# w_ada by blocks of output columns, with q and k of the first three chunks per block, in a hybrid layer on eight cores

## The diff under test

w_ada's shift and scale columns are laid out on the host in eight blocks of 2 x 128 output columns, so that each block of 1 MB gives shift and scale of 128 features at once. The q and k columns come as a tensor of their own, loaded from the start beside w_ada. The first three chunks of x are transposed unmodulated into hT; VectorE modulates feature block k of all three in place as soon as block k of w_ada is through, and TensorE then adds that block's part to q and k of the three chunks, in six banks; w_ada's products run two blocks ahead on TensorE. The first rows' product is turned round: the float32 weights are now the 128x128 stationary side, with two columns moving, and its sum over the feature dimension is a product with ones. Seven of the eight casts of the q and k weights move from VectorE to ScalarE. The other w_in groups are laid out in contiguous rows. In the loop the product of z with its factors is made in two halves of 512 columns, and q of the next chunk waits for the first half only, k for the second. Some loads and small steps (wo, sq, xs, rs, rt) are placed later.

```diff
+        s4, U, qk0 = sb("s4", [128, 4, NB]), sb("U", [128, 8]), sb("q0k0", [128, 8])
...
         pq0, pq1, p2, p3 = pq[:, 0:512], pq[:, 512:1024], pr[:, 0:512], pr[:, 512:1024]
         p4, p5, p6, p7 = p4[:], p56[:, 0:512], p56[:, 512:1024], p7[:]
-        b_qk = lambda c: (pr[:], pq[:], pr[:])[c] if c < N0 else pq[:]
-        b_v = lambda c: (p5, p6, p5)[c] if c < N0 else p5
+        b_qk = lambda c: (pr[:], pq[:], p56[:])[c] if c < N0 else pq[:]
+        b_v = lambda c: (p2, pq0, p5)[c] if c < N0 else p5
...
             front(0)
 
-            e.wait_ge(s_["pe_ada"], 3)
             front(1)
-            e.wait_ge(s_["pe_ada"], 5)
             front(2)
-            e.wait_ge(s_["pe_ada"], 6)
             for k in range(8):
-                load(wq_stage[k], win_d[k * 128:(k + 1) * 128, O_RQ:O_RQ + 1024], f"wq{k}")
+                load(wq_stage[k], wqk_d[k * 128:(k + 1) * 128, :], f"wq{k}")
+            front(3)
             load(cmask[:], cmask_d[:, :], "c1")
             load(wsTf[:], wsT_d[:, :], "c1")
             load(lngB[:], lng_d[:, :], "c2")
-            front(3)
+            e.wait_ge(d_["w_gv"], 32)
             front(4)
+            qk_transpose(2)
+            e.wait_ge(d_["w_gg"], 32)
             front(5)
-            front(6)
-            front(7)
-            e.wait_ge(s_["dve_s4"], 3)
-            load(s4b[:], s4[1:2, :], "s4")
-            e.wait_ge(d_["w_gg"], 32)
+            e.wait_ge(d_["w_gu"], 32)
             for k in range(4):
-                if k == 2:
...
-            def wload(dst, src, c0, width, sem):
-                for kk in range(2):
-                    e.dma_start(out=dst[:, kk * 4:(kk + 1) * 4, c0:c0 + width],
-                                in_=src[kk * 512:(kk + 1) * 512, c0:c0 + width].rearrange("(k p) c -> p k c", p=128)
-                                ).then_inc(d_[sem], 16)
-
-            for k in range(8):
+            def wada(k):
                 if k >= 4:
                     e.wait_ge(s_["pe_ada"], k - 3)
-                e.dma_start(out=wa_stage[k % 4], in_=wada_d[k * 128:(k + 1) * 128, 0:2048]).then_inc(d_[f"wa{k % 4}"], 16)
+                e.dma_start(out=wa_stage[k % 4], in_=wada_d[k * 128:(k + 1) * 128, :]).then_inc(d_[f"wa{k % 4}"], 16)
+
+            def wload(group, sem):
+                for kk in range(2):
+                    e.dma_start(out=w_in[:, group, kk * 4:(kk + 1) * 4, :].rearrange("p k c -> p (k c)"),
+                                in_=win_d[group * 128:(group + 1) * 128, kk * 2048:(kk + 1) * 2048]).then_inc(d_[sem], 16)
...
-            for c in range(N0):
-                rs(c)
+            wada(0)
+            wada(1)
             e.wait_ge(s_["dve_r0"], 1)
             e.tensor_tensor(out=rstd0[:], in0=r0t[:], in1=neghalf[:, 0:NB], op=ALU.pow).then_inc(s_["pool_r0"], 1)
-
-            e.wait_ge(d_["wq4"], 16)
-            wload(w_in, win_d, O_RV, 512, "w_rv")
-            wload(w_in, win_d, O_GV, 512, "w_gv")
-            wload(w_in, win_d, O_RG, 512, "w_rg")
-            wload(w_in, win_d, O_GG, 512, "w_gg")
-            wload(w_in, win_d, O_GU, 512, "w_gu")
+            rs(0)
+            wada(2)
+            rs(1)
+            wada(3)
+            rs(2)
+            for k in range(4, 8):
+                wada(k)
+            e.wait_ge(d_["wq5"], 16)
+            wload(O_RV, "w_rv")
+            wload(O_GV, "w_gv")
+            wload(O_RG, "w_rg")
+            wload(O_GG, "w_gg")
+            wload(O_GU, "w_gu")
             e.wait_ge(s_["pe_ada"], 8)
             for kk in range(2):
-                e.dma_start(out=gate_stage[:, kk * 4096:(kk + 1) * 4096].rearrange("p (k c) -> p k c", k=4),
-                            in_=wada_d[kk * 512:(kk + 1) * 512, 2048:3072].rearrange("(k p) c -> p k c", p=128)).then_inc(d_["gate"], 16)
-
+                e.dma_start(out=gate_stage[:, kk * 4096:(kk + 1) * 4096], in_=wgate_d[:, kk * 4096:(kk + 1) * 4096]).then_inc(d_["gate"], 16)
             e.dma_start(out=w_out[:, 0:4, :], in_=wout_d[0:512, :].rearrange("(k p) c -> p k c", p=128)).then_inc(d_["w_o"], 16)
+            rot(0)
             rs(3)
...
+            rot(1)
+            rot(2)
+            lnr_(0)
+            gnr_(0)
             e.wait_ge(d_["c2"], 16)
-            rot(0)
-            rs(5)
-            rot(1)
-            lnr_(0)
-            rot(2)
-            gnr_(0)
             ln(0)
             lnr_(1)
...
-            def project(ps, c, col0, sem):
-                if c < XT:
-                    e.wait_ge(s_["dve_hT"], c + 1)
+            def project(ps, c, group, sem):
+                if c < N0:
+                    e.wait_ge(s_["dve_hm"], 8)
+                elif c < XT:
+                    e.wait_ge(s_["dve_hT"], c - N0 + 1)
                 else:
-                    e.wait_ge(s_["act_hT"], c + 1)
+                    e.wait_ge(s_["act_hT"], c - N0 + 1)
                 for k in range(8):
-                    ins = e.matmul(ps, lhsT=hT[c % 3][:, k, :], rhs=w_in[:, k, col0:col0 + 512], start=(k == 0), stop=(k == 7))
+                    ins = e.matmul(ps, lhsT=hT[c % 3][:, k, :], rhs=w_in[:, group, k, :], start=(k == 0), stop=(k == 7))
                 if sem is not None:
                     ins.then_inc(s_[sem], 1)
 
             def qk_(c):
+                if c > LO:
+                    e.wait_ge(s_["dve_zt"], 2 * (c - LO) - 1)
                 project(b_qk(c)[:, 0:512], c, O_RQ, None)
+                if c > LO:
+                    e.wait_ge(s_["dve_zt"], 2 * (c - LO))
...
+            def ada(k):
+                e.wait_ge(d_[f"wa{k % 4}"], 16 * (k // 4 + 1))
+                if k > 0:
+                    e.wait_ge(s_["dve_gs"], 2 * k)
+                for t in range(2):
+                    for kk in range(8):
+                        ins = e.matmul(p4[:, t * 16 + 2 * k:t * 16 + 2 * k + 2], lhsT=wa_stage[k % 4][:, kk * 256 + t * 128:kk * 256 + (t + 1) * 128],
+                                       rhs=cTb[:, kk, :], start=(t == 0 and kk == 0), stop=(t == 1 and kk == 7))
+                ins.then_inc(s_["pe_ada"], 1)
+
+            def first_qk(k):
+                e.wait_ge(s_["dve_hm"], k + 1)
+                if k < 7:
+                    e.wait_ge(s_["act_cast"], k + 1)
+                else:
+                    e.wait_ge(s_["dve_cast"], 1)
+                for c in range(N0):
+                    for half in range(2):
+                        ins = e.matmul(b_qk(c)[:, half * 512:(half + 1) * 512], lhsT=hT[c][:, k, :], rhs=w_in[:, O_RQ + half, k, :],
+                                       start=(k == 0), stop=(k == 7))
+                    if k == 7:
+                        ins.then_inc(s_["pe_k"], 1)
+
             def first_q0k0(k):
                 e.wait_ge(d_[f"wq{k}"], 16)
-                for half in range(2):
-                    ins = e.matmul(pq[0:NB, half * 512:(half + 1) * 512], lhsT=Lq[:, k, :], rhs=wq_stage[k][:, half * 512:(half + 1) * 512],
-                                   start=(k == 0), stop=(k == 7))
+                e.wait_ge(s_["dve_lq"], k + 1)
+                for j in range(8):
+                    ins = e.matmul(p7[:, 2 * j:2 * j + 2], lhsT=wq_stage[k][:, j * 128:(j + 1) * 128], rhs=Lq[:, k, :],
+                                   start=(k == 0 and j == 0), stop=(k == 7 and j == 7))
                 ins.then_inc(s_["pe_q0"], 1)
 
+            e.wait_ge(s_["dve_s0"], 1)
+            e.wait_ge(s_["dve_ones"], 1)
+            e.matmul(p5[:, 0:NB], lhsT=ones_f[:], rhs=sqs[:], start=True, stop=True).then_inc(s_["pe_s0"], 1)
             e.wait_ge(s_["act_c"], 1)
+            ada(0)
+            x_transpose(0)
+            ada(1)
+            x_transpose(1)
+            x_transpose(2)
+            e.wait_ge(s_["dve_r0"], 1)
             for k in range(8):
-                e.wait_ge(d_[f"wa{k % 4}"], 16 * (k // 4 + 1))
-                for j in range(16):
-                    ins = e.matmul(p6[:, j * 2:(j + 1) * 2], lhsT=wa_stage[k % 4][:, j * 128:(j + 1) * 128], rhs=cTb[:, k, :],
-                                   start=(k == 0 and j == 0), stop=(k == 7 and j == 15))
-                ins.then_inc(s_["pe_ada"], 1)
-                if k == 3:
-                    e.wait_ge(s_["dve_s0"], 1)
-                    e.wait_ge(s_["dve_ones"], 1)
-                    e.matmul(p5[:, 0:NB], lhsT=ones_f[:], rhs=sqs[:], start=True, stop=True).then_inc(s_["pe_s0"], 1)
-            x_transpose(0)
-            e.wait_ge(s_["dve_lq"], 2)
-            for k in range(8):
+                if k + 2 < 8:
+                    ada(k + 2)
+                first_qk(k)
                 first_q0k0(k)
-                if k in (1, 3):
-                    e.wait_ge(s_["dve_hT"], k // 2 + 1)
-                    x_transpose(k // 2 + 1)
-
-            e.wait_ge(s_["dve_cast"], 8)
-            qk_(0)
-            e.wait_ge(s_["dve_q0"], 1)
-            qk_(1)
+
+            e.wait_ge(s_["dve_s4"], 1)
+            e.matmul(p7[:, 16:24], lhsT=ones_f[:], rhs=qk0[:], start=True, stop=True).then_inc(s_["pe_s4"], 1)
```

(172 more changed lines are left out.)

20 lines of the change are left out of this document (4 added, 16 removed).

## The computation

```python
mod = einsum('bd,de->be', silu(c), w_ada) + b_ada
shift, scale, gate = split(mod, 3, axis=-1)
h = rmsnorm(x, g_pre) * (1.0 + scale[:, None, :]) + shift[:, None, :]
proj = einsum('bsd,de->bse', h, w_in)
gu, gv, gg, rq, rk, rv, rg = split(proj, PROJ_SPLITS, axis=-1)   # 7 groups of 512 columns
y_gmlp = gmlp_branch(gu, gv, gg, gmlp_ln_g, gmlp_ws, gmlp_bs)    # u * (tril(W_s) LN(v) + b) * silu(gate), chunks of 128
y_ret = retention_branch(rq, rk, rv, rg, positions, ret_gn_g)    # rotary q, k; chunkwise retention; LN; * silu(gate)
y = concatenate([y_gmlp, y_ret], axis=-1)
y = rmsnorm(einsum('bsm,md->bsd', y, w_out), g_post)
return x + gate[:, None, :] * y
```

## The kernel as it stood

| | before |
|---|---|
| times of three runs | 669.08, 648.6, 672.08 us |
| profiled execution | 648.32 us, span 646.7 us (cores 644.5 to 646.8) |
| TensorE busy | 579.4 us (90% of the span) |
| TensorE busy between 299 and 467 us | 166.95 of 168 us |
| VectorE, ScalarE, GpSimd busy | 60%, 56%, 57% |
| TensorE's share of the chain that ended last | 64% |
| DMA | 90.97 MB, mean 141 GB/s |

### Profiler output for the unedited kernel

One profiled execution on the slowest core, in us unless ns is written; L12 is line 12 of the kernel. 1 busy time (PEld: TensorE's weight loads), 2 busy tenths in 40 slices (PEclk: granted clock), 3 DMA queues, 4 the chain that ended last, 5 costly groups with the idle time before them and its releaser, 6 DMA issues.

```text
span 646.7 us, 12711 instructions; the slowest of 8 cores (644.5 to 646.8 us)
## 1 busy us (share of the span) xinstructions
PE 579.4 (90%) x3266; PEld 278.8 (43%) x3266; DVE 388.5 (60%) x1143; ACT 363.9 (56%) x830; POOL 367.5 (57%) x498
## 2 busy tenths in 40 slices
PE   0169778798979999999999999999999999999994
PEld 0123334453434444444444444444444444444442
DVE  1036543664657865586558555855586666865576
ACT  2234037553653766666666766676657666665343
POOL 2126263433773666666666677766766666666531
PEclk9999889988999999999999999999999999999999
DMA  8999999523353655556554564676745554443323
GB/s 142 198 314 213 196 188 187 172 83 82 90 140 87 132 142 146 147 145 129 146 143 137 145 137 133 146 147 145 142 131 136 135 147 115 98 101 99 98 72 142
DMA packets 111726, 90.97 MB, mean 141 GB/s; under 512 B 89768, under 2 KB 95272, under 8 KB 111656
## 3 DMA queue, kind: packets, MB, share of 16 engines
q1 hardware_dynamic: 103640, 77.58, 46.9%
q0 software_dynamic: 8016, 12.58, 13.2%
HBM read 64.19 MB, written 16.78 MB: 125 GB/s over the span
## 4 chain that ended last, share of the span: by engine, by line
PE 64%; POOL 9%; DVE 9%; DMA 8%; issue 6%; ACT 2%; DVEq 1%; POOLq 0%; ACTq 0%; SPq 0%
PE pr L426 17%; PE pq L426 13%; PE pq L489 13%; PE p L426 12%; DMA stage<-w_ada 5%; DMA qkT<-qk 3%; PE pq L500 2%; DVE tmpz L1028 2%; POOL qk L326 2%; POOL qk L325 1%; POOL xb L351 1%; POOL lnr L309 1%; DVE y L964 1%; POOL vln L317 1%; DVE ug L957 1%
## 5 line engine op out<-in xcount | busy, mean ns | idle before, releaser
L426 PE MATMUL pr<-w_in_sb,hT 128*128 128x512 bf16 x760 | 176.2, 382 | 0.0
L426 PE MATMUL p<-w_in_sb,hT 128*128 128x512 bf16 x520 | 126.7, 389 | 0.0
L426 PE MATMUL pq<-w_in_sb,hT 128*128 128x512 bf16 x512 | 117.4, 382 | 2.5 <-DVE tmpz L1028 2.3
L426 PEld LDWEIGHTS pr<-w_in_sb,hT 128*128 128x128 bf16 x760 | 74.0, 98 | 90.9 <-issue 5.7
L489 PE MATMUL pq<-w_out_sb,yT 128*128 128x512 bf16 x464 | 105.0, 379 | 0.2 <-issue 0.2
L306 POOL TENSOR_TENSOR lnr<-lnmv,eps 128x4 f32<-128x4 f32 x32 | 6.5, 203 | 136.9 <-DVE lnmv L937 136.9
L766 ACT ACTIVATE vh<-pr,lnb,lnr 128x128 f32<-128x128 f32 x120 | 45.2, 457 | 68.3 <-POOL lnb L311 68.3
L745 ACT ACTIVATE hT<-hT,shT,gsT 128x128 bf16<-128x128 bf16 x200 | 79.6, 493 | 0.0
L426 PEld LDWEIGHTS pq<-w_in_sb,hT 128*128 128x128 bf16 x512 | 48.4, 98 | 59.2 <-issue 5.2
L1019 DVE TENSOR_SCALAR zra<-zss 128x1 f32<-128x1 f32 x32 | 6.8, 213 | 110.4 <-ACT junk L800 110.4
L800 ACT ACTIVATE junk<-pq 128x512 bf16<-128x512 f32 x58 | 34.6, 597 | 64.2 <-PE pq L489 64.1
(11 more groups left out here) (148 smaller groups left out, 825.4 us busy)
## 6 DMA issues: line engine op xcount, KB each, us to landing
xf<-x SPq DMA_DIRECT2D x32, 512.0 KB, 4.7
xb<-x SPq DMA_DIRECT2D x29, 512.0 KB, 3.7
out<-xb SPq DMA_DIRECT2D x29, 512.0 KB, 2.7
w_in_sb<-w_in POOLq DMA_DIRECT2D x10, 512.0 KB, 28.1
stage<-w_ada POOLq DMA_DIRECT2D x8, 512.0 KB, 14.0
stage<-w_ada POOLq DMA_DIRECT2D x2, 1024.0 KB, 52.6
xb<-w_in SPq DMA_DIRECT2D x3, 512.0 KB, 11.1
gp<-w_in SPq DMA_DIRECT2D x2, 512.0 KB, 14.2
```

Source lines behind the costliest of these rows:

```text
L426: ins = e.matmul(ps, lhsT=hT[c % 3][:, k, :], rhs=w_in[:, k, col0:col0 + 512], start=(k == 0), stop=(k == 7))
```

## Expected

From about 131 us on TensorE was taken to run nearly without a gap, so mainly the start could move. From 648.5 us, 7 (q and k), 4 (chain behind) and 1.5 (z) came off: 636 us, range 630 to 645 us.

## Measured

Run time went up by 0.85%.

| | before | changed |
|---|---|---|
| times compared | 647.33 to 648.6 us (three runs) | 651.87 to 655.18 us, median 653.39 (six runs) |
| ratio changed : before | | 1.0085, interval 1.0071 to 1.0099 |
| spans of the eight cores | 644.5 to 646.8 us | 641.4 to 650.2 us |

The changed kernel is 0.85% slower.

What follows compares the result with a forecast made beforehand.

Steps and rivals of the forecast that it cites:

- q and k done at 55 us, 7 us earlier: At the start of the kernel: q and k were to be done at 55 us, 7 us before 62.0.
- 5 to 6 us of TensorE: Block stage: TensorE work added per block by q and k, w_ada and the float32 row product, close to the loads' pace.
- the estimate of 50 us: Loads at the start: w_ada, w_qk and three chunks of x were all to be in at 50 us.
- The strongest counter-case: Block stage: float32 weight loads take twice the estimate, q and k end at 75 us, the whole takes 656 us.
- the estimate of 3 to 4 us per block: Block stage: TensorE time for the float32 row product in 16 instructions, since two such loads took 0.50 us.
- The chain behind q and k, 4 us less: From q and k to the first mix, through VectorE, GpSimd and ScalarE: same links, but 4 us less.
- the two reasons given: For the 4 us: GpSimd's rotation of chunk 2 (2.5 us) no longer behind the first statistics; chunk 2's v earlier.
- z in halves, 1.5 us: In the loop: halving z's product was to take 1.5 us from TensorE's 2.3 us wait for q and k's banks.

## Afterwards

### Why the prediction was wrong

**The outcome and its main cause.** The forecast was 636 us, 2% faster; measured was 653.4 us, 0.85% slower. The main cause is that the block stage (q and k of three chunks, added up behind each block of w_ada) finishes no earlier than the old order: 61.4 us against 60.3 (mean of the cores, last of three chunks against the first one before), where the forecast had 55. From 28 us on TensorE is its limit, busy for 33.3 of the 34 us from 28 to 62 in core 0, and about half of each block is the float32 row product, the first rows times the q and k weights. With that product alone in bf16, at a lower accuracy of that product, q and k were done at 54.8 us and the kernel took 647.2 us instead of 653.4. A second cost of 4 us, in the first passes of the loop, turns "no gain" into a loss: the transpose of chunk 3's q and k lands late. With this undone too, by four landing places for w_out's blocks, the kernel took 642 to 645 us, against 648 for the kernel before.

**The step that failed: q and k done at 55 us, 7 us earlier.** Per block the prediction had 5 to 6 us of TensorE and set them beside the loads, all in by 50 us. It never wrote down when the first block can start. Eight such blocks end at 55 us only if the first starts before 15 us. It starts at 28.2 us (mean of the cores). The modulation of block 0 needs all three chunks of x, transposed, and in core 3 ScalarE's square of the first begins at 11.83 us behind its load and the scaling of the third at 21.39 us; then come the transpose at 22.79 us, the copy, the modulation and the shift and scale of block 1, on which the next product of w_ada waits. That this start is what sets it was read from the waits and not tried. The block itself was put too high, 5 to 6 us: it takes 3.4 us at the fast rate and 6.2 at the slow one, and from the first to the eighth block (59.8 - 28.2) / 7 = 4.5 us in the mean. The loads were hardly an obstacle, and the estimate of 50 us for them was good: the cast of the seventh w_qk block starts at 47.25 us in core 3, when TensorE was at its fourth block, and with the row product in bf16 w_ada's last block was taken up at 47.9 to 49.9 us. In the changed kernel three cores waited for w_ada within the stage, 0.5 to 1.2 us each.

**The strongest counter-case had the right name and the wrong size.** It said that the float32 weight loads take twice the estimate of 3 to 4 us per block and that q, k end at 75 us. The row product takes 1.7 us for its 16 instructions at the fast rate, half of the estimate, and 3.3 at the slow one, which is the estimate. In bf16 its eight cost 0.2 to 0.26 us from start to start. The Trainium skill, in "TensorE: Matmul & The Clock Gate", section "Weight-path perf modes — Fast Weight Load (FWL) and DoubleRow", says that fast weight load is on for 128 weights of a type other than FP32; the trace agrees in direction, 16 float32 loads against 8 bf16 ones for the same product, 0.105 us each against 0.026.

**Not in the sum at all: slow TensorE.** Over the cores the stage ends between 56.6 and 65.0 us, since 2 to 5 of the eight blocks run wholly or in part at the slow rate, 0.43 us per 512 columns (1.2 GHz), and not at 0.216 (2.4 GHz). In core 7 the granted clock was 0.52 between 44 and 64 us, after 16 us at 1.00 with TensorE 93% busy. In core 3 the blocks of 27 to 53 us ran at half rate while the column still said 1.00. By these durations TensorE, fast all the way, would be through at 53 us (28.2 + 6 x 3.4 + 3.0 + 1.4, an estimate: the seventh block has no w_ada product beside it, and of the eighth only q and k count). So the slow rate may be worth as much as the row product's type; only the product was tried. With 47 added matmuls that kept TensorE busy from 5 us on the first blocks were fast, and q and k were still done at 61.7 us, since a spell with a granted clock of 0.5 came later in every core. In Part 1 of the same page, section "What's actually happening", the Trainium skill says that the throttled state is the default and activity releases it; the first blocks of that run agree, the later spell, with TensorE 100% busy at 0.51, does not. In the changed kernel the spell begins within 2 us of a wait of 0.5 to 1.2 us for w_ada in cores 4, 5 and 7, and in core 1 without one. Why it comes is open.

**The chain behind q and k, 4 us less: near in size.** From q, k to the first mix (the first product with w_s) it went from 45.6 to 42.4 us, 3.2 less; 1.3 us of that went again before the scores of chunk 2, where the loop begins. Whether it came from the two reasons given, GpSimd's rotation of chunk 2 and the earlier v, was not tried.

**Missed: the price of moving w_out's scalings.** The prediction took nothing for the steps that the diff places later. Two scalings on ScalarE moved into the loop; the sync queue waits for each before it loads the next block of w_out. So five loads of 512 KB pile up and are issued from 126.28 us on in core 3, right ahead of the transposes of q and k, and TensorE waits 2.3 to 4.1 us for them where it had not waited before. With the scalings put back this stretch took 43.9 us instead of 48.1 and the kernel 649.8 us. But put back ahead of the loop they cost 1.5 us, and 6 to 11 us of waiting once q and k are early, because ScalarE gets w_out's first block only at 108 to 110 us; with the bf16 row product and the scalings put back together the kernel took 650 to 653 us.

**z in halves, 1.5 us: about right.** TensorE's wait for z's product is gone from the trace. With the product in one piece again the loop took 1.1 us more. The median of the times rose from 653.4 to 655.7 us, but the two intervals touch.

**What no run gives back.** Even the best kernel, with the bf16 row product and the four landing places, took 644.6 us in its profiled execution, 8 to 9 us above the forecast. Its stages say where: q and k gained 5.1 us and not 7, since the 62.0 us of the forecast was the latest core of the old kernel and the mean was 60.3; the chain to the first mix gained 2.1 us and not 4; 2.0 us were lost again up to the scores of chunk 4; the loop behind them gained 2.0 us, 0.5 more than forecast; and the slowest core ended 4.5 us behind the mean, 643.0 against 638.5, where it had been 1.0 before.

### What to carry to other kernels

When work is to be hidden behind loads, write down the first start of the pipeline and its longest step, not only the sum of the bytes: here, in one core, seven of the eight q and k weight blocks were in at 47 us and TensorE had done three of its eight. If the steps that remain are many small products with wide weights, look at the weights' type first. And a small step moved on one engine moves every queue that waits for it: follow it to what that queue issues next.

### What was not expected of the hardware

- TensorE's rate in an almost fully busy stage differed from core to core in the same execution: 2 to 5 of eight blocks of equal work were slow in whole or in part, and the granted clock between 44 and 66 us was 1.00 in core 0, 0.68 in core 4 and 0.53 in core 7. The ends of the cores lie 8.8 us apart, against 2.3 us in the kernel before.
- In core 3 the half rate did not show in the granted clock (1.00 for 27 to 53 us): there the duration of a known matmul, 0.43 us and not 0.216 for 512 columns, was the surer sign.
- Busy TensorE early did not save it from the slow rate later: with 47 added matmuls the first blocks were fast in all cores, and core 3 still ran at a granted clock of 0.51 and 0.50 from 44 to 64 us.
- A transpose by DMA pays for the loads right ahead of it in its queue: issued only 1.6 us later than before, but behind five loads of 512 KB, it kept TensorE waiting 3.6 us in core 3.
